# Differential attention in a large two-block kernel: values four units behind scores, another tile order, squares on GpSimd, scalings between splits

### Which function is being tuned?

```python
def rms_norm(x, gain):
    xf = x.astype(jnp.float32)
    y = xf * lax.rsqrt(jnp.mean(xf * xf, axis=-1, keepdims=True) + NORM_EPS)
    return (y * gain.astype(jnp.float32)).astype(x.dtype)

def diff_attention(h, pos, w_qkv, w_o, lq1, lk1, lq2, lk2, subln, lambda_init):
    proj = h @ w_qkv
    q, k, v = jnp.split(proj, [DIFF_QK_WIDTH, 2 * DIFF_QK_WIDTH], axis=-1)
    ...                                     # rotary on q and k; lam from lq1 to lk2
    def block(args):                        # 128 queries
        qblk, qpos = args
        s = jnp.einsum('bhqd,bhkd->bhqk', qblk.astype(f32), kf) * scale
        s = jnp.where(pos[None, :] <= qpos[:, None], s, -jnp.inf)
        att = jax.nn.softmax(s, axis=-1).reshape(bsz, DIFF_HEADS, 2, Q_BLOCK, s_len)
        w = att[:, :, 0] - lam * att[:, :, 1]
        return jnp.einsum('bhqk,bhkd->bhqd', w, vf)
    out = lax.map(block, (q_blocks, qpos_blocks))
    ...
    out = rms_norm(out, subln) * (1.0 - lambda_init)
    out = out.transpose(0, 2, 1, 3).reshape(bsz, s_len, DIFF_WIDTH).astype(h.dtype)
    return out @ w_o
```

### Which lines change?

- TensorE transposes unit n - 3 and multiplies unit n - 4 with the values after the scores of n (before n - 2 and n - 3). Scores move to banks 4 to 7, transposes to 0 and 1, values to 2 and 3.
- The tiles of a head come in the order 0, 2, 3, 1.
- ScalarE no longer squares the heads (four activations with an accumulated sum for each head). GpSimd squares a head in one operation, and VectorE sums it in one reduce.
- The barrier between projections and attention is gone; TensorE waits for the last rotated key tile, and before the first values for the last value tiles. The mask's table is loaded with the rotary tables, and the mask is made during the projections.
- The variance and root are made for heads 0 to 5 in the last units and for 6 and 7 later (before: 0 to 6, and 7). VectorE scales three heads first, and the other scalings stand between the splits. Three heads are transposed before the output projection and five within its first three units (before four and four).

```diff
@@ -661,7 +661,8 @@
             dense_units(st, q.u, n_u, conv, q, last, between if c == 0 else None)
             q.u += n_u
 
-    def dense_pe(p, st, name, widths, x_of, kt, mode="fm", ntile=4, n=512, after=None, between=None):
+    def dense_pe(p, st, name, widths, x_of, kt, mode="fm", ntile=4, n=512, after=None, between=None,
+                 within=None):
         for c, width in enumerate(widths):
             nt = (width // 128) if mode == "fm" else ntile
             bs = [p.bank((name, c, m)) for m in range(nt)]
@@ -696,6 +697,8 @@
                                   key if stop else None, end)
                     if last and after is not None:
                         after(c, m)
+                    if within is not None and c == 0:
+                        within(k0 // u.kt, m)
                 i = k0 // (UNIT // width)
                 k0 += u.kt
                 p.note((st.tag, "used", u.i))
@@ -3179,11 +3182,15 @@
 
     rotc = {"cos": BPT[:, 0:512], "sin": BPT[:, 512:1024], "rot": BPT[:, 1024:1152]}
     rtmp = a(20480, 512)
+    caus = BPT[:, 1152:1280]
+    causb, identb = BPT[:, 1280:1344].bitcast(BF16), BPT[:, 1344:1408].bitcast(BF16)
 
     def rot_load(g):
         for name in ("cos", "sin", "rot"):
             o_, n_ = TOFF[name]
             load(g, "t_" + name, rotc[name], I["tabs"][:, o_:o_ + n_])
+        o_, n_ = TOFF["caus"]
+        load(g, "t_caus", caus, I["tabs"][:, o_:o_ + n_])
 
     def rot_again(g):
         g.wait_ge(*dve("rotated", ("k3", 0, 3)))
@@ -3985,6 +3992,9 @@
         v.tt(nlam, le[:, 1:2], le[:, 0:1], ALU.subtract)
         v.ts(nlam, nlam, -LAMBDA_INIT, None, ALU.add, None)
         v.ts(slc, C("subln"), 1.0 - LAMBDA_INIT, None, ALU.mult, None)
+        v.wait_ge(*loaded("t_caus"))
+        v.copy(identb, ident)
+        v.ts(causb, caus, -1.0, None, ALU.mult, None, "mask")
         yield
 
     def lam_pe(p):
@@ -4029,8 +4039,7 @@
     OO = a(0, 4096, 512)
     EE = [[a(4096, 512), a(4608, 512)], [a(5120, 512), a(5632, 512)], [a(20480, 512), a(22528, 512)]]
     WT = [a(6144 + p * 512, 512) for p in range(2)]
-    caus = a(7680, 128)
-    causb, identb = a(7824, 64).bitcast(BF16), a(7888, 64).bitcast(BF16)
+    QTILE = (0, 2, 3, 1)
     hsum, hrms = a(7952, 32), a(7984, 32)
     mxc = [a(7808 + 2 * p, 2) for p in range(3)]
     dn1, ratio = [a(7816 + p, 1) for p in range(3)], [a(7819 + p, 1) for p in range(3)]
@@ -4038,55 +4047,62 @@
     sqh = a(21504, 512)
     OHL = (r(8192, 4096, 512), r(12288, 4096, 512))
 
-    def caus_load(q):
-        tab(q, "caus", 7680)
+    def tile_of(u):
+        return u // 4, QTILE[u % 4]
+
+    def score_bank(u, s_):
+        return 4 + 2 * (u % 2) + s_
 
     def scores_pe(p, u):
-        h, i = u // 4, u % 4
+        h, i = tile_of(u)
         nk = (i + 1) * 128
         for s_ in range(2):
             ps = slice(s_ * 64, s_ * 64 + 64)
-            b = p.bank(("sc", u, s_), at=2 * (u % 2) + s_)
+            b = p.bank(("sc", u, s_), at=score_bank(u, s_))
             p.claim(("sc", u, s_))
             p.mm(PB[b][:, 0:nk], Q8[ps, h, i * 128:nk], K8[ps, h, 0:nk], True, False, count=True)
 
     def masked_pe(p, u):
-        i = u % 4
+        i = tile_of(u)[1]
         for s_ in range(2):
             p.wait_ge(*dve("mask"))
-            p.mm(PB[2 * (u % 2) + s_][:, i * 128:(i + 1) * 128], identb, causb, False, True, ("sc", u, s_))
+            p.mm(PB[score_bank(u, s_)][:, i * 128:(i + 1) * 128], identb, causb, False, True, ("sc", u, s_))
 
...
     def turned_pe(p, u):
-        i, q, x = u % 4, u % 2, u % 3
-        b = p.bank(("tr", u), at=4 + q)
+        i, q, x = tile_of(u)[1], u % 2, u % 3
+        b = p.bank(("tr", u), at=q)
         p.wait_ge(*dve("diff", u))
         p.claim(("tr", u))
         for j in range(i + 1):
@@ -4094,55 +4110,53 @@
             p.tp(PB[b][:, js], EE[x][0][:, js], ("tr", u) if j == i else None)
 
...
     def values_pe(p, u):
-        h, i, q = u // 4, u % 4, u % 2
-        b = 6 + h % 2
-        if i == 0:
+        (h, i), q = tile_of(u), u % 2
+        b = 2 + h % 2
+        first = u % 4 == 0
+        if first:
             p.bank(("heads", h), at=b)
             p.claim(("heads", h))
+        if u == 0:
+            p.wait_ge(*act("v8", 1, 2))
+            p.wait_ge(*dve("v8", 1, 3))
         p.wait_ge(*act("wt", u))
         for j in range(i + 1):
             js = slice(j * 128, (j + 1) * 128)
             p.mm(PB[b][:, i * 128:(i + 1) * 128], WT[q][:, js], V8[:, j, h * 128:(h + 1) * 128],
-                 i == 0 and j == 0, j == i, ("pv", u) if j == i else None)
-
-    def head_act(q, u):
-
-        h, i = u // 4, u % 4
-        if h and i < 2:
-            head_sum(q, h - 1, 2 * i)
-            head_sum(q, h - 1, 2 * i + 1)
-        if i == 3:
-            q.wait_ge(*pe("pv", u))
-            q.copy(OO[:, h, :], PB[6 + h % 2][:, :], ("head", h))
-            q.free(("heads", h))
-
-    def head_sum(q, h, i):
-        js = slice(i * 128, (i + 1) * 128)
-        q.act(sqh[:, js], OO[:, h, js], ACT.Square, "head sums", accum=hsum[:, 4 * h + i:4 * h + i + 1])
-
-
-
-    def scaled_by(h):
-        return dve("scaled", h)
+                 first and j == 0, j == i, ("pv", u) if j == i else None)
+
+    def head_act(q, h):
+        q.wait_ge(*pe("pv", 4 * h + 3))
+        q.copy(OO[:, h, :], PB[2 + h % 2][:, :], ("head", h))
+        q.free(("heads", h))
+
+    def squares_pool(g):
+        for h in range(8):
+            g.wait_ge(*act("head", h))
+            if h:
+                g.wait_ge(*dve("head sums", h - 1))
+            g.tt(sqh, OO[:, h, :], OO[:, h, :], ALU.mult, ("head squares", h))
+
+    def head_sums_dve(v, h):
+        v.wait_ge(*pool("head squares", h))
+        v.reduce(hsum[:, 4 * h:4 * h + 4], sqh.rearrange("p (i d) -> p i d", d=128), ALU.add, ("head sums", h))
 
     def head_turn_pe(p, h):
-        b = p.bank(("ht", h), at=h % 4)
-        p.inuse.append(b)
-        p.wait_ge(*scaled_by(h))
+        b = p.bank(("ht", h), at=(2, 0, 1, 3)[h % 4])
+        p.wait_ge(*dve("scaled", h))
         p.claim(("ht", h))
         for i in range(4):
             js = slice(i * 128, (i + 1) * 128)
             p.tp(PB[b][:, js], OO[:, h, js], ("ht", h) if i == 3 else None)
-        p.inuse.remove(b)
 
     def head_scale_dve(v, h):
         x = OO[:, h, :].rearrange("p (i d) -> p i d", d=128)
...
     def attn_pe(p):
+        p.wait_ge(*dve("rotated", ("k8", 1, 3)))
+        for n in range(34):
             if n < 32:
                 scores_pe(p, n)
                 masked_pe(p, n)
-            if 2 <= n < 34:
-                turned_pe(p, n - 2)
             if n >= 3:
-                values_pe(p, n - 3)
-            if n == 34:
-                p.turn = 4
-        for h in range(4):
-            head_turn_pe(p, h)
-
-    def heads_between_pe(p):
-        def f(i):
-            if i < 2:
-                head_turn_pe(p, 4 + 2 * i)
-                head_turn_pe(p, 5 + 2 * i)
+                turned_pe(p, n - 3)
+            if n >= 4:
+                values_pe(p, n - 4)
+        turned_pe(p, 31)
+        values_pe(p, 30)
+        head_turn_pe(p, 0)
+        values_pe(p, 31)
+        head_turn_pe(p, 1)
+        head_turn_pe(p, 2)
+        p.turn = 4
+
+    def heads_within_pe(p):
+        def f(i, m):
+            if 2 * i + m // 2 + 3 < 8 and m % 2 == 0:
+                head_turn_pe(p, 2 * i + m // 2 + 3)
         return f
 
     def attn_act(q):
-        caus_load(q)
-        for n in range(36):
+        for n in range(35):
+            if n >= 3:
+                turned_act(q, n - 3)
             if n < 32:
                 exps_act(q, n)
-            if 2 <= n < 34:
-                turned_act(q, n - 2)
-            if n >= 4:
-                head_act(q, n - 4)
-            if n == 33:
-                q.note("sums of seven")
+            if n == 31:
                 root_heads_act(q, 0)
-        for i in range(4):
-            head_sum(q, 7, i)
+            if n >= 8 and n % 4 == 0:
+                head_act(q, n // 4 - 2)
+        head_high(q, 0)
+        head_act(q, 7)
+        head_high(q, 1)
+        head_high(q, 2)
+        head_high(q, 3)
         root_heads_act(q, 1)
-        for h in range(8):
+        for h in range(4, 8):
             head_high(q, h)
 
-    HEADS = (slice(0, 28), slice(28, 32))
+    HEADS = (slice(0, 24), slice(24, 32))
 
     def root_heads_act(q, x):
 
         q.wait_ge(*dve("head var", x))
         q.act(hrms[:, HEADS[x]], hrms[:, HEADS[x]], ACT.Sqrt, ("head root", x))
 
-    def root_heads_dve(v, x):
-        v.wait_ge(*act("sums of seven" if x == 0 else "head sums"))
+    def head_var_dve(v, x):
         v.recip(rdn[:, HEADS[x]], dn0[:, HEADS[x]])
         v.tt(hsum[:, HEADS[x]], hsum[:, HEADS[x]], rdn[:, HEADS[x]], ALU.mult)
         v.tt(hsum[:, HEADS[x]], hsum[:, HEADS[x]], rdn[:, HEADS[x]], ALU.mult)
         v.ts(hrms[:, HEADS[x]], hsum[:, HEADS[x]], 1.0 / 128, EPS, ALU.mult, ALU.add, ("head var", x))
+
+    def head_rms_dve(v, x):
```

(75 more changed lines are left out.)

### What did one profiled run look like?

One profiled execution on the slowest core, in us unless ns is written; L12 is line 12 of the kernel. 1 busy time (PEld: TensorE's weight loads), 2 busy tenths in 40 slices (PEclk: granted clock), 3 DMA queues, 4 the chain that ended last, 5 costly groups with the idle time before them and its releaser, 6 DMA issues.

```text
span 2946.1 us, 33812 instructions
## 1 busy us (share of the span) xinstructions
PE 2777.8 (94%) x13072; PEld 1997.3 (68%) x13072; DVE 1575.2 (53%) x1973; ACT 1153.6 (39%) x1506; POOL 240.3 (8%) x232
## 2 busy tenths in 40 slices
PE   7988899999999999999799989999999988999998
PEld 4855575556655555566487768888877756888887
DVE  6557654556655555566455564444465465434446
ACT  4242313445554444455323243222353275322334
POOL 1054730000100000000100000000000000000000
PEclk9987989999999999999999989999999988999999
DMA  7244839999999999999853123232322201233210
GB/s 245 71 136 136 287 122 399 411 411 415 415 415 416 413 365 367 416 419 418 339 189 102 63 101 125 90 107 87 108 93 79 87 8 44 90 96 101 93 58 29
DMA packets 163339, 615.97 MB, mean 209 GB/s; under 512 B 15349, under 2 KB 33795, under 8 KB 112644
## 3 DMA queue, kind: packets, MB, share of 16 engines
q1 hardware_dynamic: 149232, 571.39, 51.3%
q0 software_dynamic: 9840, 30.78, 3.1%
q10 hardware_dynamic: 4100, 11.59, 1.0%
HBM read 596.88 MB, written 25.43 MB: 211 GB/s over the span
## 4 chain that ended last, share of the span: by engine, by line
PE 44%; DVE 4%; ACT 1%; DMA 1%; issue 1%; DVEq 0%; SPq 0%; ACTq 0%
PE ps L274 43%; DVE arena L194 1%; ACT arena L239 1%; DMA arena<-row_scratch 1%; PE ps L292 1%; DVE arena_r L205 0%; DVE ring_r L480 0%; DVE arena L217 0%; ACT wunits L470 0%; PE ps L286 0%; DVE arena L213 0%; DVE arena L199 0%; DVE H L194 0%; DVE ring L221 0%; ACT arena_r L239 0%
## 5 line engine op out<-in xcount | busy, mean ns | idle before, releaser
L274 PE MATMUL ps<-arena_r,wunits 128*128 128x512 f32 (+1 forms) x3520 | 1099.4, 394 | 14.6 <-DVE arena_r L205 6.1
L480 DVE TENSOR_TENSOR ring_r<-ring,wunits 128x1024 fp32r<-128x1024 f32 (+1 forms) x513 | 615.0, 1220 | 633.2 <-ACT wunits L470 621.2
L470 ACT ACTIVATE wunits<-ring 128x1024 fp32r<-128x1024 f32 (+1 forms) x513 | 529.6, 1049 | 715.9 <-PE ps L274 685.7
L274 PEld LDWEIGHTS ps<-arena_r,wunits 128*128 128x128 f32 x3520 | 663.5, 190 | 161.1 <-issue 12.0
L274 PE MATMUL ps<-arena_r,ring_r 128*128 128x512 f32 (+1 forms) x1760 | 688.3, 391 | 0.0
L274 PE MATMUL ps<-wunits,arena_r 128*128 128x512 f32 x1792 | 510.4, 397 | 3.8 <-ACT wunits L470 3.8
L274 PEld LDWEIGHTS ps<-wunits,arena_r 128*128 128x128 f32 x1792 | 333.1, 188 | 89.4 <-ACT wunits L470 11.1
L274 PEld LDWEIGHTS ps<-arena_r,ring_r 128*128 128x128 f32 x1760 | 334.0, 190 | 69.6
L274 PE MATMUL ps<-ring,arena 128*64 128x512 f32 (+2 forms) x1408 | 353.3, 587 | 16.1 <-issue 6.8
L274 PE MATMUL ps<-arena 128*64 128x512 f32 (+10 forms) x1500 | 258.1, 424 | 31.0 <-DVE BPT L194 5.9
L274 PEld LDWEIGHTS ps<-ring,arena 128*64 128x64 f32 (+1 forms) x1408 | 118.7, 144 | 204.0 <-issue 181.0
(11 more groups left out here) (189 smaller groups left out, 1871.5 us busy)
## 6 DMA issues: line engine op xcount, KB each, us to landing
ring<-in_w_gu SPq DMA_DIRECT2D x163, 1024.0 KB, 16.3
ring<-in_w_down SPq DMA_DIRECT2D x125, 1024.0 KB, 15.6
arena<-in_w_gu SPq DMA_DIRECT2D x93, 1024.0 KB, 15.3
ring<-in_w_ada SPq DMA_DIRECT2D x48, 512.0 KB, 5.4
ring<-in_ffn_w_gate SPq DMA_DIRECT2D x44, 512.0 KB, 3.7
ring<-in_ffn_w_up SPq DMA_DIRECT2D x44, 512.0 KB, 3.7
ring<-in_ffn_w_down SPq DMA_DIRECT2D x40, 512.0 KB, 3.6
ring<-in_diff_w_qkv SPq DMA_DIRECT2D x24, 512.0 KB, 3.7
```

Source lines behind the costliest of these rows:

```text
L274: ins = self.e.matmul(o, l_, r_, start=start, stop=stop, skip_group_check=True)
L470: q.inc(q.e.activation(h, raw, ACT.Copy), (st.tag, "hi", i))
L480: q.inc(q.e.tensor_tensor(lo, raw, h.bitcast(F32), ALU.subtract), (st.tag, "lo", i))
```

### How fast was the old version?

| what | before |
|---|---|
| median of three runs | 2946.98 us |
| the profiled execution | 2947.97 us, span 2946.1 us |
| TensorE (PE) busy, whole span | 2777.8 us (94%) |
| VectorE (DVE) busy | 1575.2 us (53%) |
| ScalarE (ACT) busy | 1153.6 us (39%) |
| GpSimd (POOL) busy | 240.3 us (8%) |
| attention, end of the value projection to the start of the output projection | 2355.3 to 2462.3 us |

### What was expected?

The prediction took TensorE to bound the changed heads, at 8.6 us or more (9.4 taken). Savings of 4 + 2 + 13 + 6.5 + 1.5 = 27 us gave 2920 us, 8 times in 10 between 2906 and 2934.

### Did it help?

Faster: a run takes 0.75% less time than it did.

The changed kernel took 2923.83 us (median of four runs, 2921.57 to 2925.61) against 2944.62 us for the kernel before, measured beside it: a ratio of 0.9925, 95% interval 0.9909 to 0.994, so 20.8 us faster. The two profiled executions differ by 22.3 us of span (2946.1 and 2923.8), and the attention starts at the same moment in both (VectorE's last weight split ahead of it at 2356.56 and 2356.51).

A forecast was written before the change was run, and what follows sets the result against it.

The forecast's parts named there:

- The start, 4 us: Start of the attention: barrier, mask's load (2.54 us) and making leave the chain, the first tile still fills its pipeline; 4 us saved.
- A first head shorter by 2 us, from a better clock: First head of the attention: without the idle gap, which was followed by a granted clock of 0.66, about 2 us shorter.
- The heads, eight times 1.6 us, 13 in all: Eight attention heads: each goes from 11.0 us to 9.4, TensorE then bounding at 8.6 or more; 13 us saved.
- Heads bound by engines waiting for one another before the change, and distance and mixed tile sizes to hide it: Attention heads: bound by a unit's step latency; one unit more of distance and mixed tile sizes hide most of it.
- The tail, 6.5 us: Attention's end: six heads' roots made early, three scalings before the first split, the rest beside the projection; 6.5 us saved.
- 1.5 us from less idle time before the projection: Output projection: its first 17.7 us ran at a clock of 0.83; less idle time before it gives back perhaps 1.5 us.
- The way to a slower kernel, scores waiting for exponentials and GpSimd's squares holding up VectorE: Heads stay at 11 us or grow to 12, the tail gains nothing, the kernel takes 2956 us; chance of slower 0.02.

### Why was the prediction right, and which terms were off?

The kernel became 20.8 us faster (2944.62 to 2923.83 us, ratio 0.9925, 95% interval 0.9909 to 0.994), against a forecast of 27 us less and 2920 us, 2906 to 2934 as its range. No single part of the change is the cause; three carry it about equally, as undoing one at a time shows. Measured from VectorE's last weight split ahead of the attention to the end of one profiled execution of each kernel, the changed kernel takes 567.3 us and the kernel before 589.5, 22.2 more. With transposes two and values three units behind the scores again it takes 573.1 (+5.8). With the squares back on ScalarE it takes 573.4 (+6.1). With all eight scalings, and the norm of the last two heads, ahead of the first low part (the split that the output projection starts on) it takes 573.7 (+6.4). The barrier put back costs 0.6 and the old tile order 0.4, both small. These add up to 19.3 of 22.2 us, if the parts may be added though they act on the same loop. The mask made early was not tried alone; the 2.9 us left over fit the 3.0 us that its load and making took on the chain before.

The sum of 27 us was too high by about 5, and most of that is one term: the first head, which was to become 3.6 us shorter (1.6 as every head and 2 from the clock) and saved nothing.

**The start, 4 us: right (3.5 measured).** From the end of the value projection to the first reduce it was 6.13 us and is 2.63. Before, 2.54 us of the mask's load and 0.5 us of its making stood on the chain. The barrier, which the prediction named beside them, is worth little: with it put back the first reduce came 0.8 us later behind VectorE's weight split, and the stretch to the end grew by 0.6, since VectorE is splitting that weight anyway.

**A first head shorter by 2 us, from a better clock: wrong.** The step was: the idle gap was followed by a granted clock of 0.66, so without it the first head is shorter. The first head took 8.60 us before and 8.62 after, at a granted clock of 0.55 and 0.56. So the clock falls with the gap or without it. That TensorE still waits there while the first tiles pass through the other engines (busy in 7.20 of 8.62 us) is a likely reason, not a tested one. With the tiles in the order 0, 1, 2, 3 the first two heads took 8.37 and 8.36 us, the second at a clock of 1.00; in the changed order the second took 9.68 at 0.86.

**The heads, eight times 1.6 us, 13 in all: nearly right in size (11.8), wrong in what bounds them.** The prediction took 11.0 us for a head before, TensorE as the new bound at 8.6 us or more, and put 9.4. Its 11.0, and the busy times it gave a head, were read from a window of 11 us that is no head: from first reduce to first reduce the heads took 10.07 to 12.40 us after the first, with VectorE busy in 7.25 (not 8.01) and from the third on ScalarE in 8.9 (not 8.09). The steady heads now take 9.16 us (11.37 on average before), but VectorE bounds them: 7.94 us busy, and a gap behind each of some 17 operations. With its 0.27 us ratio operation done twice in each unit a head took 10.68 us; had TensorE been the bound, that would have been hidden. The bound could have been read ahead: VectorE was busy in 7.25 us of a head, one reduce of 0.69 makes 7.94, and 17 gaps of about 0.07 us make 9.16. Its operations of one element still take 0.16 and 0.27 us, where the reduce of 512 elements takes 0.69. The Trainium skill (VectorE: DVE Perf Modes, "The TRN2 errata — SBUF-src ops pay a fixed extra latency per instruction") says that operations whose source is in SBUF pay a fixed extra cost for each instruction and not one that grows with their size. These durations agree with a fixed part. That the size held is luck: VectorE's floor happens to lie 0.24 us from the one assumed for TensorE. In the seven heads after the first 11.8 us came, where 11.2 were forecast.

**Heads bound by engines waiting for one another before the change, and distance and mixed tile sizes to hide it: right for the distance, wrong for the sizes, and only one of two reasons.** With the old distance alone a head took 10.35 us and VectorE waited 5.8 us in four heads for scores, which stood behind transposes that waited for VectorE. With the squares alone back on ScalarE a head took 9.92 us, with ScalarE at work all the time and VectorE waiting 6.3 us for it. The heads therefore needed both, distance for 1.2 us a head and ScalarE's relief for 0.8. Mixed tile sizes did not hide it: in the order 0, 1, 2, 3 a steady head took 9.39 us. A better clock is not the main reason: before the change one head ran at a granted clock of 1.00 and took 10.90 us, the next at 0.85 and took 11.08. Only one, at 0.72, took 12.40, so a low clock may account for about 1.4 us of the 11.8.

**The tail, 6.5 us: right (5.8 measured).** From the end of the last weights to the first output projection matmul it was 13.24 us and is 7.44. With the eight scalings and the last two heads' sums and root ahead of the first low part again, that part came 5.5 us later; 1.34 us of this is VectorE waiting for GpSimd's square of the last head. What is left of the tail is TensorE's: it is busy in 6.58 of the 7.44 us, at a granted clock of 0.52. ScalarE's table load of 1.28 us is still on the chain, between the last exponentials and the copies behind them, but it now runs while VectorE makes the last weights. For it the Trainium skill (ScalarE: Activation LUTs, "What ACT_TABLE_LOAD costs") gives about 1283 ns, as measured here, and a drain of about 1380 ns besides; this trace shows no drain, for ScalarE's operation before the load ends at 2432.51, the load runs from 2432.53 to 2433.81, and the next operation starts at 2433.82.

**1.5 us from less idle time before the projection: right in direction (1.1).** Its first 17.72 us ran at a granted clock of 1.00, after 0.84 in the same stretch before. No run separates the clock from the other order of work there.

**The way to a slower kernel, scores waiting for exponentials and GpSimd's squares holding up VectorE: it did not cost time in the heads.** TensorE waits for ScalarE there (3.9 us in four heads), but off the chain. No wait of VectorE for GpSimd is in the trace of the steady heads, and its weighted differences average 0.35 to 0.75 us by size, as before. In the tail the squares do hold VectorE up: while GpSimd squared the seventh head (1.04 us from 2435.33) one scaling took 1.56 us instead of 0.69. The times are ns, least, median and most of four operations:

```profile
L194 DVE TENSOR_TENSOR arena<-arena x4: 183/691/1561, 2434.4 to 2437.0; 128x512 f32<-128x512 f32 x3, 128x24 f32<-128x24 f32 x1
```

With the squares on ScalarE the same three scalings averaged 0.69 us. The first low part waits for ScalarE at that time, so the 0.87 us cost nothing here. Later VectorE waits 1.21 us for the last head's square, beside the projection.

### What carries over to other kernels?

For a loop that runs on three engines, add up one round for each engine, busy time plus a gap for every dependent operation; the largest sum is the floor, and here it was VectorE's (7.94 us and 17 gaps), though TensorE was busy longest (8.2 us). Cut the rounds at an event of the loop, not at round numbers. A deeper pipeline (1.2 us a head) and work moved off the next engine (0.8) each bring the loop nearer to that floor, and undoing one at a time in the finished kernel tells their shares apart. Look past the loop as well: scalings and the last heads' norm moved behind the start of the next matmuls brought 6.4 us, as much as either change to the heads.

### What was not expected of the hardware?

- In the one profiled execution with 1.2 us a head more on VectorE, TensorE ran four heads at a granted clock of 0.75 to 0.88 (a mix of its levels of 1.2 and 2.4 GHz) where it had 1.00, and the heads grew by 1.5 us. That the slower VectorE lowered the clock is not shown.
- A VectorE operation with two inputs in SBUF took 1.56 us instead of 0.69 while GpSimd squared a head (1.04 us). In the steady heads the squares hardly overlap such an operation.
- The granted clock was as low in the first head without the idle gap ahead of it as with it (0.56 and 0.55).
- The start of the attention moved by 11 us between profiled executions (2351.73 to 2362.59), though the two kernels with these extremes, the old tile order and the ratio operation twice, are the same ahead of it. That is half of the whole effect; a stretch cut at a common event resolves what the total time does not.
